# Decoder-layer kernel: the stick-breaking branch's output projection computed from split halves in three passes instead of plain float32 products

## What was changed

The four slots of `w_br_sb` become ordinary products: their weights are split by ScalarE and VectorE into pairs of the ring of seven, and TensorE makes three float32r passes over them. The branch output is split too, into `oSH` (ScalarE) and `oSL` (VectorE, after its splits of the stick-breaking stage and ahead of its merge work), and TensorE waits for both. In the merge stage the calls to split are moved by the two slots that now stand among them. The stream of slots, their order and their bytes stay as they are. As the list of splits is no longer without these slots, the six slots ahead of the stick-breaking stage's end, which were two unsplit and four split ones, are now six split ones.

```diff
--- before.py
+++ after.py
@@ -361,7 +361,7 @@
             MG[g] = own(tiles("w_mg", g), 4, b, OWN)
 
         GLA_BR, NSA_BR = ([own(tiles(n, g), 2, b + g, None) for g in range(2)] for n, b in (("w_br_gla", 2), ("w_br_nsa", 4)))
-        SB_BR = [Product("N", tiles("w_br_sb", g), 2, [b], [(None, 512)], whole=True) for g, b in ((0, 0), (1, 7))]
+        SB_BR = [own(tiles("w_br_sb", g), 2, b, None) for g, b in ((0, 0), (1, 7))]
         WO = [own(tiles("w_out", g), 4, 2 + g, None) for g in range(2)]
         CH = FF // 512
         UP = [own(tiles("w_up", i), 4, i % 2, None) for i in range(CH)]
@@ -480,7 +480,7 @@
         vcn = at("vcn", CONSTS + 11.5, [P, 2 * ND])
         oG = (at("oGH", X + 90, [P, 4, P], F32R), at("oGL", X + 92, [P, 4, P], F32R))
         oN = (at("oNH", X + 45, [P, 4, P], F32R), at("oNL", X + 47, [P, 4, P], F32R))
-        oS = at("oS", X + 77, [P, 4, P])
+        oS = (at("oSH", X + 77, [P, 4, P], F32R), at("oSL", X + 79, [P, 4, P], F32R))
         kH = [at("ksH", X + 32, [P, S], F32R), at("kwH", X + 40, [P, NWT * P], F32R)]
         kL = [at("ksL", X + 36, [P, S], F32R), at("kwL", X + 42.5, [P, NWT * P], F32R)]
         table = [at(f"table{i}", X + 45 + 4 * i, [P, S]) for i in range(2)]
@@ -2152,7 +2152,7 @@
             roots = Roots("e_r", *stat_rows(0, 0, 1), D)
             TURN = (4, 5, 6, 7)
             OUT_COLUMNS = ((0, 512), (512, 768), (768, 1024))
-            splits = [s for s in block_slots("ffn", "sb", SPLITS_AHEAD) if not slots[s].g.whole]
+            splits = list(block_slots("ffn", "sb", SPLITS_AHEAD))
             def quarter(ap, q):
                 return ap[:, 4 * q:4 * q + 4, :].rearrange("p k c -> p (k c)")
 
@@ -2170,7 +2170,7 @@
 
             @block.tensor
             def _(pe):
-                pe.wait_ge(sb_ok, 1)
+                pe.wait_ge(sb_ok, 2)
 
                 def turn_merged(q):
                     pe.wait_ge(summed, q + 1)
@@ -2196,14 +2196,14 @@
                     product_slot(pe, UP[i], j, h2H, h2L)
 
                 for j in range(2):
-                    whole_slot(pe, SB_BR[0], j, oS)
+                    product_slot(pe, SB_BR[0], j, *oS)
                 for j in range(2):
                     product_slot(pe, LATE_MG, j, hH, hL)
                 turn_merged(0)
                 for j in range(2, 4):
                     product_slot(pe, LATE_MG, j, hH, hL)
                 for j in range(2):
-                    whole_slot(pe, SB_BR[1], j, oS)
+                    product_slot(pe, SB_BR[1], j, *oS)
                 mix_out(0, 0)
                 mix_out(0, 1)
                 turn_merged(1)
@@ -2269,14 +2269,14 @@
                     act.copy(quarter(h2H, q), bank[TURN[2 + q]][:, :]).then_inc(high_ok, 1)
 
                 act.wait_ge(sb_valued, NT)
-                act.copy(oS[:, :, :].rearrange("p h c -> p (h c)"), sb_out[:, :]).then_inc(sb_ok, 1)
+                act.copy(oS[0][:, :, :].rearrange("p h c -> p (h c)"), sb_out[:, :]).then_inc(sb_ok, 1)
                 for g in EARLY + DURING:
                     wait_emptied(act, g, 0)
                 act.activation(gates[:, 0:3, :], gates[:, 0:3, :], ACT.Sigmoid).then_inc(gates_ok, 1)
                 act.activation(gates[:, 4:6, :], gates[:, 4:6, :], ACT.Sigmoid).then_inc(gates_ok, 1)
-                split(3)
+                split(4)
                 merged_high(0)
-                split(1)
+                split(2)
                 b = wait_bank(act, LATE_MG, 0)
                 empties(act.activation(gates[:, 3, :], b[:, :], ACT.Sigmoid, scale=r_own), LATE_MG, 0)
                 split(4)
@@ -2364,14 +2364,17 @@
                     dve.wait_ge(high_ok, q + 3)
                     dve.tensor_tensor(quarter(h2L, q), bank[TURN[2 + q]][:, :], quarter(h2H, q).bitcast(F32), ALU.subtract).then_inc(low_ok, 1)
 
+                dve.wait_ge(sb_ok, 1)
+                dve.tensor_tensor(oS[1][:, :, :].rearrange("p h c -> p (h c)"), sb_out[:, :],
+                                  oS[0][:, :, :].rearrange("p h c -> p (h c)").bitcast(F32), ALU.subtract).then_inc(sb_ok, 1)
                 gla_part(0)
                 gla_part(1)
                 nsa_part(0)
                 sb_part(0)
                 nsa_part(1)
-                split(2)
+                split(3)
                 merged_low(0)
-                split(2)
+                split(3)
                 sb_part(1)
                 split(2)
                 merged_low(1)
```

## The program it belongs to

```python
def reference(x, ...):
    for l in range(DEPTH):                     # DEPTH is 1
        h = _rms(x, ln_mix_g[l])
        proj = h @ w_in[l]
        ...
        o_gla = _gla(...)
        o_sb = _stick_breaking(sq, sk, sv)     # 1024 x 512
        o_nsa = _nsa(...)
        g_a, g_b, g_c = jnp.split(jax.nn.sigmoid(mgate), N_BRANCHES, axis=-1)
        merged = (g_a * (o_gla @ w_br_gla[l]) + g_b * (o_sb @ w_br_sb[l])
                  + g_c * (o_nsa @ w_br_nsa[l]))
        x = x + merged @ w_out[l]
        h = _rms(x, ln_mlp_g[l])
        x = x + jnp.square(jax.nn.relu(h @ w_up[l])) @ w_down[l]
    return x
```

## The kernel as it stood

| what | value |
|---|---|
| median of 3 runs | 506.7 us (506.34 to 535.25) |
| profiled execution, its own time | 506.47 us |
| its span, slowest core (all cores 502.9 to 504.7) | 504.7 us |
| granted TensorE clock, by core | 0.999 to 1.0 |
| TensorE busy | 492.4 us (98%) |
| VectorE busy | 371.3 us (74%) |
| ScalarE busy | 316.4 us (63%) |
| GpSimd busy | 104.7 us (21%) |
| chain that ended last | TensorE 77%, VectorE 10%, ScalarE 6%, DMA 4% |

### Profiler output for the unedited kernel

The page is one execution under the profiler, slowest core; times in us unless marked ns, Lnnn a source line. Parts: engine busy times, 40 slices in busy tenths (PEclk is TensorE's granted clock), DMA queues, the critical chain, the costliest instruction groups (busy, mean ns, idle before and its releaser), DMA issues.

```text
span 504.7 us, 6870 instructions; the slowest of 8 cores (502.9 to 504.7 us)
## 1 busy us (share of the span) xinstructions
PE 492.4 (98%) x2518; PEld 406.2 (80%) x2522; DVE 371.3 (74%) x511; ACT 316.4 (63%) x458; POOL 104.7 (21%) x59
## 2 busy tenths in 40 slices
PE   7999998999999999999899999999999999999997
PEld 4998876788888888778788878888887677888885
DVE  3876799795524603949878777679898899989992
ACT  3946895896320133342252568798997679988880
POOL 1000000000005446666433119950000000000000
PEclk9999999999999999999999999999999999999999
DMA  7962756999234121352171349969899999999951
GB/s 217 319 220 77 190 166 155 300 269 331 99 98 101 49 79 45 97 156 83 28 178 47 83 79 276 314 223 298 280 294 336 326 341 339 308 340 331 324 180 42
DMA packets 30659, 101.17 MB, mean 200 GB/s; under 512 B 5649, under 2 KB 6161, under 8 KB 30626
## 3 DMA queue, kind: packets, MB, share of 16 engines
q1 hardware_dynamic: 30626, 100.74, 64.6%
HBM read 99.08 MB, written 0.60 MB: 198 GB/s over the span
## 4 chain that ended last, share of the span: by engine, by line
PE 77%; DVE 10%; ACT 6%; DMA 4%; issue 2%; SPq 0%; DVEq 0%; ACTq 0%
PE bank L303 58%; PE bank L1626 3%; PE bank L1643 2%; DVE wl L280 2%; ACT wh L268 2%; DMA stage<-w_gr 2%; DMA xt<-xt 2%; PE bank L1596 2%; DVE la L1037 1%; PE bank L319 1%; PE bank L1225 1%; DVE ge L1030 1%; DVE la L1024 1%; PE bank L1600 1%; PE bank L1934 1%
## 5 line engine op out<-in xcount | busy, mean ns | idle before, releaser
L280 DVE TENSOR_TENSOR wl<-stage,wh 128x1024 fp32r<-128x1024 f32 (+1 forms) x125 | 148.8, 1226 | 28.8 <-ACT wh L268 28.2
L268 ACT CAST wh<-stage 128x1024 fp32r<-128x1024 f32 (+1 forms) x140 | 141.9, 1045 | 33.7 <-PE bank L303 32.4
L303 PE MATMUL bank<-wh,hH 128*128 128x512 f32 (+3 forms) x272 | 105.2, 387 | 4.4 <-DVE wl L280 2.6
L303 PE MATMUL bank<-wh,hL 128*128 128x512 f32 (+3 forms) x272 | 102.1, 375 | 0.0
L303 PE MATMUL bank<-wl,hH 128*128 128x512 f32 (+3 forms) x272 | 102.0, 375 | 0.0
L280 POOL TENSOR_TENSOR wl<-stage,wh 128x1024 fp32r<-128x1024 f32 x30 | 72.5, 2435 | 28.3 <-ACT wh L268 27.2
L303 PEld LDWEIGHTS bank<-wh,hH 128*128 128x128 f32 x272 | 51.2, 188 | 15.4 <-DVE wl L280 4.6
L266 POOL TENSOR_TENSOR wh<-stage,one 128x1024 fp32r<-128x1024 f32 x15 | 28.4, 1896 | 153.6 <-PE bank L303 153.6
L303 PEld LDWEIGHTS bank<-wl,hH 128*128 128x128 f32 x272 | 51.1, 188 | 8.7
L303 PEld LDWEIGHTS bank<-wh,hL 128*128 128x128 f32 x272 | 51.2, 188 | 6.5 <-issue 0.2
L303 PE MATMUL bank<-hH,wh 128*128 128x512 f32 x128 | 51.3, 401 | 0.0
(11 more groups left out here) (341 smaller groups left out, 861.1 us busy)
## 6 DMA issues: line engine op xcount, KB each, us to landing
stage<-w_up SPq DMA_DIRECT2D x32, 512.0 KB, 17.7
stage<-w_down SPq DMA_DIRECT2D x32, 512.0 KB, 18.7
stage<-w_mg SPq DMA_DIRECT2D x24, 512.0 KB, 7.5
stage<-w_gv SPq DMA_DIRECT2D x8, 512.0 KB, 18.2
stage<-w_gk SPq DMA_DIRECT2D x8, 512.0 KB, 6.5
stage<-w_sk SPq DMA_DIRECT2D x8, 512.0 KB, 3.7
stage<-w_sv SPq DMA_DIRECT2D x8, 512.0 KB, 3.6
table<-bias_rev SPq DMA_DIRECT2D x8, 512.0 KB, 5.4
```

The costliest lines, as they stand in the source:

```text
L268: ins = eng.copy(dst, src)
L280: eng.tensor_tensor(WL[x_.part][:, :, 0:n], staged(x_), WH[x_.part][:, :, 0:n].bitcast(F32), ALU.subtract).then_inc(w_low[x_.part], 1)
L303: last = pe.matmul(dst, lhs, rhs, start=(j == 0 and n == 0), stop=(j == g.nslots - 1 and n == 5))
```

## A guess before measuring

TensorE was taken as the limit where the change acts; its 1.38 us saving was outweighed by late splits on ScalarE and VectorE. The sum, +3 us less some 0.4, gave 509.3 us, between 506.9 and 511.8.

## Timing with the edit

Change in run time: +3.2%.

The kernel after takes 522.9 us (median of 4 runs, 522.44 to 523.26) against 506.69 us; the ratio is 1.0321, with a 95% interval of 1.0291 to 1.0351. It is slower by 3.2%. One of the four runs of the kernel before took 535.25 us, with no clocks on record; the other three took 506.34 to 506.70 us, and the ratio leaves it out.

The account below looks back on a forecast made before the run.

Parts of the forecast that it names:

- the price of the pause: Ahead of the merge: TensorE waits 1.7 us for the output's low half, leaving the first two slots about 1 us later.
- Three dense passes over the four slots save TensorE 1.38 us: Branch projection: a split pair of slots takes 2.74 us against 3.43 unsplit, so four slots cost 5.48 instead of 6.86 us.
- the prediction has 505.4: Whole kernel: the time in us if VectorE's gaps absorbed everything.
- VectorE and ScalarE are late at the merge: Before the merge: added splits delay both output halves, ScalarE's to 383.9, VectorE's to near 385.4; VectorE starts merging about 2.3 us late.
- The second transpose and what follows it shift by 2 to 3 us: Merge: the second transpose moves from 399.2 to about 401.3 us, the low half after it by about 3 us.
- 3 less 0.4: Whole kernel: the sum of the shifts, +3 us less some 0.4, giving about 509.3 us.
- The way to over 2% slower: First MLP slots: late pairs keep split engines behind, late stage buffers starve loads; about 518 us, chance of over 2% slower 0.04.

## Looking back

### Why the prediction was wrong

The forecast was 509.3 us (506.9 to 511.8), no change beyond 2%. The kernel took 522.9 us against 506.69.

**The main cause of the slowdown, which no step of the prediction had.** The change makes TensorE stand still for 1.70 us on all eight cores just before the projection of the stick-breaking branch, and in every run one to four pairs of cores had a low mean clock. In the profiled run two pairs fell from 1.00 to 0.81 of the full clock 4 to 5 us after the stop and stayed there to the end. The fallen cores took 521.2 to 521.5 us, those at full clock 505.9 to 507.5 us: 14.5 us between the means of the two groups, where the change cost 16.2 us in all. That the pause is the cause was shown by adding and removing it. With the kernel before, its products unsplit and nothing more split, a pause of 1.50 us alone gave pairs with the mean clock of this fall (0.948 to 0.953) in 6 of 6 runs, where the kernel before had no such pair in 13 runs on the same chip; in the traced run the clock fell near 389 us. With the kernel after and its pause filled by eight matmuls, again on that chip, none of 20 pairs had it in 6 runs; the other four had a mean of 0.90 or less, from which it can't be told whether this fall is in it. (On that chip and a third, runs of the kernel before have a fall as well, but an early one, with a mean of 0.943.) With the kernel after, all its splits and passes kept but only four slots split ahead, so that there is no pause, no core fell in 4 runs and the time was 508.65 us, 2.2 us above the kernel before at full clock on the same chip; no kernel with the pause was run on that chip. Three dense passes without the pause, on other operands than the weights, gave no such fall in 38 of 40 pairs in 10 runs; the other two had means of 0.817 and 0.858, too low to tell.

**The step that failed** is the price of the pause. The prediction foresaw the pause itself well ("TensorE, ready at 383.7, waits 1.7 us"; measured 1.70 us) and then charged it only its own length, by rows at full clock, as about 1 us net of the saving. Every row after 390 us was priced at the clock that the profile before showed. The page before, with 9, its highest digit, in every slice of the clock, showed where the clock was and not how near it was to falling.

**Three dense passes over the four slots save TensorE 1.38 us.** Right: with the dense passes alone, two slots took 2.72 us instead of 3.43, and the kernel was faster by 0.2%. In the kernel after this saving was swallowed by waits. (If all the added work fell into idle time, 506.7 less 1.38 would be 505.3 us; the prediction has 505.4.)

**VectorE and ScalarE are late at the merge.** Their added splits were to delay the two halves of the branch output. Right in kind and nearly in size. Eleven low halves ended near 384.2 us (384.7 foretold); ScalarE waited 1.22 us for the pair of the sixth slot ahead and finished the copy of the output near 383.5 (383.9 foretold); the low half of the output was ready at 384.8 (385.4 foretold). TensorE too was ready about 0.5 us earlier than foretold, at 383.2, so the pause kept its length.

**The second transpose and what follows it shift by 2 to 3 us.** Mostly right: on core 0, at full clock, the transpose came at 400.5 us instead of 399.0, 1.5 us later where 2.1 was foretold, and the run of 24 matmuls behind it at 403.35 instead of 400.83, 2.5 us later where 3 was foretold. Cores 0, 1 and 4 ended 2.5 to 2.6 us later; a net of 2.6 was forecast, as 3 less 0.4. The shift was 0.5 us smaller and the 0.4 was not gained back, so that the two nearly cancel; the close agreement is in part luck.

**The way to over 2% slower was the wrong one.** It was thought that late stage buffers would starve the loads and bring the time to about 518 us. From 426 to 460 us the fallen core 6 had a DMA share of 1.00 and TensorE busy for 34.00 of 34 us: it waited for no load.

How the Trainium skill reads on this: its page "TensorE: Matmul & The Clock Gate", section "Seeing it yourself", describes a peak-current limiter that takes the whole die to 13/16 of 2.4 GHz once a third core on it starts dense matmuls, and holds it while the load lasts. The level agrees, 0.81 in the rows, and so does that the late fall held to the end. That the whole die falls does not agree with this trace: cores 2 and 3 fell while 0 and 1 stayed at 1.00. That dense matmuls on that many cores are enough does not agree either: in the profiled run of the kernel before, all eight cores ran the same MLP for 75 us with every clock at 1.00. Nor does the early fall of the other chips fit: traced once, it began at 40 to 42 us and ended near 199 us, with TensorE busy on both sides of its end. Here the measurement decides.

**What stays open.** Why a stop and a restart of all cores bring the fall, when the same load without a stop doesn't, was not shown. The length of the pause was not varied, and cores were not made to pause at different times, so it is not shown either that they have to pause together. Why only some pairs fall, and why the later, shorter gaps of the kernel (at 400 and 403 us on cores that stayed at full clock) brought none, is not known either. The early fall on the other chips, which the kernel before has too, was not studied. With the pause, 14 of 16 runs had the late fall; what kept it from the other two is open.

### What to carry to other kernels

On a kernel that keeps TensorE dense on all cores, a new pause on all of them can cost eight times its length: here 1.7 us of waiting brought about 14.5 us of lower clock. Look for it in the view of the cores first, and compare a core that kept its clock with the same core before; the difference is the cost of the work, the rest is the clock. When operands are to be split on engines that run in program order, keep the copy that TensorE waits for next ahead of work that serves later slots: with four instead of six slots split ahead the pause was gone and no clock fell, and 508.65 us stood against 522.9 (measured on different chips).

### What the runs showed of the hardware

The clock fell by pairs of cores (0 and 1, 2 and 3, and so on) and not by dies: in the profiled run of the kernel after, cores 2, 3, 6 and 7 fell in the same microsecond, each by its own count, and the other two pairs not at all.

A clock of 0.81 costs less than its ratio. If all the time of a matmul went with the clock, 10.93 us for 48 matmuls would become 13.5 us (10.93 / 0.81), 23% more; they took 12.61 us, 15% more. Per matmul that is 263 instead of 228 ns.

A fall can also end by itself. The early one was traced on cores 4 and 5 of the changed kernel with its pause filled; these are stretches of core 4:

```profile
40.00:42.00 2.00, 2.00 (x12) 1.90 (x11) 1.24 (x5) 2.00 (x6) 0.00 (x0) 0.91 0.19 75
42.00:44.00 2.00, 2.00 (x9) 1.69 (x8) 1.97 (x3) 0.98 (x2) 0.00 (x0) 0.81 0.07 28
...
198.00:200.00 2.00, 2.00 (x9) 1.69 (x8) 0.00 (x0) 0.00 (x0) 2.00 (x1) 0.86 0.00 0
200.00:202.00 2.00, 2.00 (x19) 1.76 (x18) 0.00 (x0) 0.22 (x1) 0.29 (x1) 1.00 0.34 33
```

TensorE was busy all the time when the clock fell and when it came back. The two cores ended about 18 us behind the others, at 524.6 and 524.4 us.
